# Boundary columns carry the middle of a block into the gated scan; layer 1's backward queries on VectorE; zeros for the attention keys beside the values' projection

**Trace summary.** The page is one execution under the profiler, slowest core; times in us unless marked ns, Lnnn a source line. Parts: engine busy times, 40 slices in busy tenths (PEclk is TensorE's granted clock), DMA queues, the critical chain, the costliest instruction groups (busy, mean ns, idle before and its releaser), DMA issues.

```text
span 2044.9 us, 30743 instructions; the slowest of 8 cores (2034.3 to 2044.9 us)
## 1 busy us (share of the span) xinstructions
PE 1778.9 (87%) x10556; PEld 839.1 (41%) x10556; DVE 871.9 (43%) x1588; ACT 815.2 (40%) x1514; POOL 450.7 (22%) x588
## 2 busy tenths in 40 slices
PE   2587698778999999999978768778899999999996
PEld 1233344353444444444434334435444444444442
DVE  1335799447542111322143678843765221123113
ACT  2445787447321111311145588844753111131111
POOL 1011488420000000000022369964000000000000
PEclk9789899899999999999989989979899999999998
DMA  8223011171223356343544201114420543456443
GB/s 195 74 59 59 1 22 22 31 164 24 83 42 69 69 107 137 69 76 69 128 88 100 45 1 22 22 30 114 74 83 1 84 81 59 82 114 128 70 71 96
DMA packets 52663, 146.51 MB, mean 72 GB/s; under 512 B 5024, under 2 KB 15520, under 8 KB 50464
## 3 DMA queue, kind: packets, MB, share of 16 engines
q0 software_dynamic: 26000, 89.29, 25.6%
q1 hardware_dynamic: 26512, 55.26, 9.0%
HBM read 214.91 MB, written 18.91 MB: 114 GB/s over the span
## 4 chain that ended last, share of the span: by engine, by line
PE 70%; DVE 9%; issue 8%; ACT 7%; POOL 4%; DMA 2%; DVEq 0%; ACTq 0%; SPq 0%; POOLq 0%
PE ps L690 39%; PE ps L1135 15%; PE ps L1081 5%; ACT SCR L1156 5%; PE ps L724 3%; DVE hT L1515 2%; ACT mixT L1156 2%; PE ps L1019 2%; PE ps L1057 2%; POOL SCR L494 1%; DVE SCR L1512 1%; PE ps L1059 1%; DMA lbc<-lbraw 1%; DVE SCR L1515 1%; DVE mixT L1515 1%
## 5 line engine op out<-in xcount | busy, mean ns | idle before, releaser
L690 PE MATMUL ps<-hT,WB 128*128 128x512 bf16 x4352 | 989.1, 386 | 65.1 <-DVE hT L1515 22.6
L690 PEld LDWEIGHTS ps<-hT,WB 128*128 128x128 bf16 x4352 | 423.1, 99 | 587.5 <-issue 116.0
L1156 ACT ACTIVATE SCR<-ps 128x512 f32<-128x512 f32 (+8 forms) x588 | 304.1, 533 | 624.4 <-PE ps L690 557.1
L1512 DVE TENSOR_TENSOR SCR<-SCR,ps 128x512 bf16<-128x512 f32 x176 | 121.1, 688 | 461.2 <-ACT SCR L1156 461.2
L1135 PE MATMUL ps<-SCR,WB 128*128 128x512 bf16 x1408 | 313.0, 379 | 0.0
L1156 ACT ACTIVATE SCR<-XT 128x512 bf16<-128x512 f32 x144 | 89.2, 628 | 357.2 <-DVE XT L1512 353.3
L1156 ACT ACTIVATE SCR<-SCR 128x512 f32<-128x512 f32 (+2 forms) x344 | 214.2, 643 | 31.7 <-POOL SCR L539 7.4
L1512 DVE TENSOR_TENSOR XT<-XT,ps 128x512 f32<-128x512 f32 x128 | 88.0, 688 | 316.6 <-PE ps L1135 268.1
L1135 PEld LDWEIGHTS ps<-SCR,WB 128*128 128x128 bf16 x1408 | 137.8, 98 | 166.1
L516 POOL DMA_DIRECT2D WB<-w_gu x44 | 31.5, 716 | 763.8 <-PE ps L690 672.6
L1081 PE MATMUL ps<-mixT,SCR 128*128 128x512 bf16 x512 | 120.3, 379 | 0.0
(11 more groups left out here) (115 smaller groups left out, 1616.4 us busy)
## 6 DMA issues: line engine op xcount, KB each, us to landing
WB<-w_gu POOLq DMA_DIRECT2D x44, 1024.0 KB, 8.6
WB<-w_dn POOLq DMA_DIRECT2D x32, 704.0 KB, 6.7
WB<-w_in POOLq DMA_DIRECT2D x14, 1024.0 KB, 8.9
mixT<-glu SPq DMA_DIRECT2D x32, 270.0 KB, 5.0
XT<-x SPq DMA_DIRECT2D x8, 1024.0 KB, 11.5
x_mid<-XT SPq DMA_DIRECT2D x32, 256.0 KB, 3.8
XT<-x_mid SPq DMA_DIRECT2D x8, 1024.0 KB, 9.8
out<-XT SPq DMA_DIRECT2D x32, 256.0 KB, 2.4
```

What stands on the lines that cost most here:

```text
L690: last = eng.matmul(bank[0:n, :], w[:, kc, c0:c0 + n], hT[:, kc, tb(blk)], start=kc == 0, stop=kc == KC - 1)
L1156: return eng.activation(out=out, in_=in_, func=func, **kw)
L1512: return eng.tensor_tensor(out=out, in0=a, in1=b, op=op)
```

**Starting point.**

- time before, median of 3 runs: 2049.33 us (2049.28 to 2050.59)
- profiled execution, its own time: 2046.46 us
- span of its slowest core: 2044.9 us (cores 2034.3 to 2044.9)
- busy: PE, DVE, ACT, POOL: 1778.9, 871.9, 815.2, 450.7 us
- recurrence of layer 0, of layer 1 (slices of the page): about 150 to 420 us, about 1160 to 1410 us

**Task.**

```python
def _chunk_gated_recurrence(q, k, v, g):
    """S_t = diag(exp g_t) S_{t-1} + k_t v_t^T ; o_t = S_t^T q_t, chunkwise.
    q, k, g: (B, H, T, dk) float32; v: (B, H, T, dv). Returns (B, H, T, dv)."""
    B, H, T, dk = q.shape
    dv = v.shape[-1]
    n = T // HG_CHUNK
    cs = lambda t: t.reshape(B, H, n, HG_CHUNK, t.shape[-1])
    q, k, v, g = cs(q), cs(k), cs(v), cs(g)
    b = jnp.cumsum(g, axis=3)
    q_in = q * jnp.exp(b)
    k_in = k * jnp.exp(-b)
    scores = jnp.einsum('bhncd,bhnsd->bhncs', q_in, k_in)
    mask = np.tril(np.ones((HG_CHUNK, HG_CHUNK), dtype=bool))
    scores = jnp.where(mask, scores, 0.0)
    o_intra = jnp.einsum('bhncs,bhnsv->bhncv', scores, v)
    b_last = b[:, :, :, -1:, :]
    d_state = jnp.einsum('bhncd,bhncv->bhndv', k * jnp.exp(b_last - b), v)
    decay = jnp.exp(b_last[:, :, :, 0, :])

    def step(S, inp):
        ds_n, dec_n, q_n = inp
        o_n = jnp.einsum('bhcd,bhdv->bhcv', q_n, S)
        return dec_n[..., None] * S + ds_n, o_n

    S0 = jnp.zeros((B, H, dk, dv), jnp.float32)
    _, o_inter = lax.scan(step, S0, (jnp.moveaxis(d_state, 2, 0), jnp.moveaxis(decay, 2, 0),
                                     jnp.moveaxis(q_in, 2, 0)))
    o = o_intra + jnp.moveaxis(o_inter, 0, 2)
    return o.reshape(B, H, T, dv)


def _hgrn2(q_raw, f_fwd_raw, f_bwd_raw, i_raw, g_raw, lb, norm_g):
    """Bidirectional HGRN2. Inputs (B, T, HG_DIM); lb (2, HG_DIM) lower bounds per direction."""
    B, T, _ = q_raw.shape
    heads = lambda t: t.reshape(B, T, HG_HEADS, -1).transpose(0, 2, 1, 3)
    q = heads(jax.nn.silu(q_raw.astype(jnp.float32)))
    v = heads(i_raw.astype(jnp.float32))

    def gates(z, lb_d):
        z = z.astype(jnp.float32)
        f = lb_d + (1.0 - lb_d) * jax.nn.sigmoid(z)
        k = (1.0 - lb_d) * jax.nn.sigmoid(-z)
        return heads(k), heads(jnp.log(f))

    k_f, g_f = gates(f_fwd_raw, lb[0])
    k_b, g_b = gates(f_bwd_raw, lb[1])
    flip = lambda t: jnp.flip(t, axis=2)
    o = _chunk_gated_recurrence(q, k_f, v, g_f) + \
        flip(_chunk_gated_recurrence(flip(q), flip(k_b), flip(v), flip(g_b)))
    o = o * lax.rsqrt(jnp.mean(o * o, axis=-1, keepdims=True) + EPS) * norm_g.astype(jnp.float32)
    o = o.transpose(0, 2, 1, 3).reshape(B, T, HG_DIM)
    return o * jax.nn.silu(g_raw.astype(jnp.float32))

for l in range(DEPTH):
    h = _rmsnorm(x, mix_norm_g[l])
    p = h @ w_in[l]
    hq, hff, hfb, hi, hg, nq, nk, nv, ca, cg = jnp.split(p, split_idx, axis=-1)
    y_hg = _hgrn2(hq, hff, hfb, hi, hg, lbs[l], hg_norm_g[l])
    y_na = _neighbourhood_attention(nq, nk, nv, na_rpb[l])
    y_cv = _conformer_conv(ca, cg, conv_w[l], conv_b[l], conv_ln_g[l], conv_ln_b[l])
    x = x + jnp.concatenate([y_hg, y_na, y_cv], axis=-1) @ w_out[l]
    h = _rmsnorm(x, ffn_norm_g[l])
    gt, up = jnp.split(h @ w_gate_up[l], 2, axis=-1)
    x = x + (jax.nn.silu(gt) * up) @ w_down[l]
return _rmsnorm(x, final_norm_g)
```

**Modification.** Three parts.

1. The middle is no longer a bias of the exponentials. GpSimd writes minus an eighth of the block's total into the four boundary columns of the gates' buffer, one for each tile, and the scan starts each tile from there. The boundary columns held zeros before, which were set once a layer; these memsets go. The scan now waits for the middle. In layer 1 the subtraction of the two totals, an instruction of its own before, is in the same instruction. Logarithms and subtraction leave the boundary columns out.
2. The backward queries of layer 1 are made by VectorE, between a state and a copy; those of layer 0 stay on GpSimd.
3. The zeros of Kbd, which GpSimd wrote at the start of step 16, are written after the last step, ahead of those of Vbd. TensorE waits for the keys' zeros before the attention, and for the values' zeros before the first product with the values.

```diff
--- before.py
+++ after.py
@@ -394,6 +394,10 @@
         def last_state(n):
 
             return n // 4, min(n % 4 * 4 + 3, 14)
+
+        def qin_b(l):
+
+            return h_dve if l else h_pool
 
         def xkey(l, h):
             return SET[h % 2]
...
@@ -520,24 +524,23 @@
 
                 if l and 0 <= n < 16:
                     pool.wait_ge(h_act, (l, "ln" + d, n))
-                    tt(B[n % 2], B[n % 2], EN, ALU.subtract).then_inc(*h_pool.by((l, "b" + d, n)))
-
-            def middle(l, d, n):
+                    o = 1 if d == "A" else 0
+                    tt(t4(B[n % 2], o, 128), t4(B[n % 2], o, 128), t4(EN, o, 128), ALU.subtract).then_inc(*h_pool.by((l, "b" + d, n)))
+
+            def middle(l, d, n, B):
 
                 if not 0 <= n < 16:
                     return
-                c, s = (16, 48) if d == "A" else (20, 52)
-                src = sm(s + n % 2)
+                s = 48 if d == "A" else 52
                 pool.wait_ge(h_act, (l, "ln" + d, n))
-                if n == 0:
-                    pool.wait_ge(misc, (l, "BA"))
-                if n >= 2:
-                    pool.wait_ge(h_act, (l, "ep" + d, n - 2))
+                src = mk_ap(small, s + n % 2, [[0, 4]])
+                out = c4(B[n % 2], 0 if d == "A" else 128, 129)
                 if l:
-                    tt(src, src, sm(s + 2 + n % 2), ALU.subtract).then_inc(*h_pool.by((l, "d" + d, n)))
-                    pool.wait_ge(h_pool, (l, "d" + d, n))
-                eng.tensor_scalar(out=mk_ap(small, c + n % 2, [[2, 2]]), in0=sm(56, 2), scalar1=src, scalar2=None,
-                                  op0=ALU.mult).then_inc(*h_pool.by((l, "r" + d, n)))
+                    eng.tensor_scalar(out=out, in0=src, scalar1=sm(s + 2 + n % 2), scalar2=-0.125, op0=ALU.subtract,
+                                      op1=ALU.mult).then_inc(*h_pool.by((l, "r" + d, n)))
+                else:
+                    eng.tensor_scalar(out=out, in0=src, scalar1=-0.125, scalar2=None,
+                                      op0=ALU.mult).then_inc(*h_pool.by((l, "r" + d, n)))
 
             def keys_forward(l, n):
                 if not 0 <= n < 16:
@@ -561,7 +564,7 @@
                    ALU.subtract).then_inc(*h_pool.by((l, "kinB", m)))
 
             def queries_backward(l, m):
-                if not 0 <= m < 16:
+                if l or not 0 <= m < 16:
                     return
                 pool.wait_ge(h_act, (l, "epB", m))
                 pool.wait_ge(h_dve, (l, "sq", m // 4 * 4 + 3 - m % 4))
@@ -603,12 +606,6 @@
                                   op1=ALU.mult).then_inc(*h_pool.by((l, "xB", m, j)))
 
             def step(l, i):
-                if i == 16:
-                    pool.wait_ge(h_pe, (l, "o1", 11))
-                    eng.memset(Kbd[0:64, :, :, 64:128], 0.0).then_inc(*a_pool.by((l, "K0")))
-                    pool.wait_ge(a_pool, (l, "K0"))
-                    eng.memset(Kbd[64:128, :, :, 0:64], 0.0).then_inc(*a_pool.by((l, "K")))
-                    pool.wait_ge(a_pool, (l, "K"))
                 scaled_backward(l, i - 4, 3)
                 keys_forward(l, i + 1)
                 keys_backward(l, i - 3)
@@ -616,14 +613,14 @@
                 gate_difference(l, "A", i + 2, BA, ENA)
                 scaled_forward(l, i, 1)
                 scaled_forward(l, i, 2)
-                middle(l, "A", i + 2)
+                middle(l, "A", i + 2, BA)
                 scaled_forward(l, i, 3)
                 scaled_backward(l, i - 3, 0)
                 scaled_forward(l, i + 1, 0)
                 gate_difference(l, "B", i - 2, BBf, ENB)
                 scaled_backward(l, i - 3, 1)
                 scaled_backward(l, i - 3, 2)
-                middle(l, "B", i - 2)
+                middle(l, "B", i - 2, BBf)
 
             eng.memset(zpad, 0.0).then_inc(*misc.by("zpad"))
             for n in range(3):
@@ -640,10 +637,6 @@
                 else:
                     pool.wait_ge(consts, "all")
                     pool.wait_ge(kb_in, "in")
-                for i in range(2):
-                    eng.memset(c4(BA[i], 0, 129), 0.0)
-                eng.memset(sm(56), 0.125)
-                eng.memset(sm(57), -0.125).then_inc(*misc.by((l, "BA")))
                 tt(dg, mk_ap(kb[:, B_CID:B_CID + 32], 0, [[0, 8], [0, 8], [1, 32]]),
                    mk_ap(cols[:, C_TAPS + l * 64:C_TAPS + l * 64 + 64], 0, [[8, 8], [1, 8], [0, 32]]),
                    ALU.mult).then_inc(*c_pool.by(l))
@@ -651,9 +644,6 @@
                     if i == 1:
                         if l == 0:
                             pool.wait_ge(x_h, (2, KC - 1))
-                        for k in range(2):
-                            last = eng.memset(c4(BBf[k], 128, 129), 0.0)
-                        last.then_inc(*misc.by((l, "BB")))
                         fetch(("h", l, 1))
                     elif i == 3:
                         fetch(("h", l, 2))
@@ -665,10 +655,12 @@
                         fetch(("nv", l))
                     step(l, i)
                 pool.wait_ge(h_dve, (l, "gB", 15))
-                eng.memset(Vbd[0:64, :, :, 64:128], 0.0).then_inc(*a_pool.by((l, "V0")))
-                pool.wait_ge(a_pool, (l, "V0"))
-                eng.memset(Vbd[64:128, :, :, 0:64], 0.0).then_inc(*a_pool.by((l, "V")))
-                pool.wait_ge(a_pool, (l, "V"))
+                pool.wait_ge(h_pool, (l, "xB", 15, 0))
+                for name, buf in (("K", Kbd), ("V", Vbd)):
+                    eng.memset(buf[0:64, :, :, 64:128], 0.0).then_inc(*a_pool.by((l, name + "0")))
+                    pool.wait_ge(a_pool, (l, name + "0"))
+                    eng.memset(buf[64:128, :, :, 0:64], 0.0).then_inc(*a_pool.by((l, name)))
+                    pool.wait_ge(a_pool, (l, name))
                 pool.wait_ge(h_pe, (l, "o", 15))
                 pool.wait_ge(h_dve, (l, "mix", 15))
                 for i in range(2):
...
@@ -1019,7 +1011,7 @@
                                 last = eng.matmul(bank[a * 64:(a + 1) * 64, r * 128:(r + 1) * 128], hT[:, kc, c0:c0 + 64],
                                                   w[:, kc, a * 128:(a + 1) * 128], start=kc == 0, stop=kc == KC - 1)
                     last.then_inc(*a_pe.by((l, "nv", g8)))
-                pe.wait_ge(a_pool, (l, "V"))
+                pe.wait_ge(a_pool, (l, "K"))
                 pe.wait_ge(h_act, (l, "orl", 15))
                 pe.wait_ge(h_dve, (l, "gm", 15))
                 pe.wait_ge(h_dve, (l, "on", 15))
@@ -1054,6 +1046,8 @@
                                 pe.wait_ge(a_act, (l, 0, "ln", g + 2))
                                 pe.wait_ge(a_dve, (l, 0, "mix", g + 2))
                         pe.wait_ge(a_act, (l, pr, "p", u))
+                        if u == 0:
+                            pe.wait_ge(a_pool, (l, "V"))
                         eng.matmul(Ob[:, c0:c0 + n], Vbd[:, pr, kr, :], PT[u % 4][:, 0:n], start=ki == 0, stop=end,
                                    skip_group_check=True)
                         eng.matmul(Db[:, c0:c0 + n], obd, PT[u % 4][:, 0:n], start=ki == 0, stop=end,
@@ -1245,13 +1239,12 @@
                 if n:
                     act.wait_ge(h_pool, (l, "kin" + d, n - 1))
                     act.wait_ge(h_dve, (l, "g" + d, n - 1))
-                else:
-                    act.wait_ge(misc, (l, "B" + d))
                 if n >= 2:
                     act.wait_ge(h_pool, (l, "r" + d, n - 2))
                 ci = (16 if d == "A" else 20) + n // 4
                 s = (48 if d == "A" else 52) + 2 + n % 2
-                fn(EN, B[n % 2], AF.Ln, scale=lbc[:, ci:ci + 1], bias=1.0,
+                o = 1 if d == "A" else 0
+                fn(t4(EN, o, 128), t4(B[n % 2], o, 128), AF.Ln, scale=lbc[:, ci:ci + 1], bias=1.0,
                    accum_out=sm(s)).then_inc(*h_act.by((l, "lb" + d, n)))
 
             def gate_ln(l, d, n, B):
@@ -1259,23 +1252,20 @@
                 if not 0 <= n < 16:
                     return
                 act.wait_ge(h_act, (l, ("lb" if l else "u") + d, n))
-                if n == 0:
-                    act.wait_ge(misc, (l, "B" + d))
                 if n >= 2:
                     act.wait_ge(h_pool, (l, "r" + d, n - 2))
                 s = (48 if d == "A" else 52) + n % 2
-                fn(B[n % 2], B[n % 2], AF.Ln, bias=1.0, accum_out=sm(s)).then_inc(*h_act.by((l, "ln" + d, n)))
+                b = t4(B[n % 2], 1 if d == "A" else 0, 128)
+                fn(b, b, AF.Ln, bias=1.0, accum_out=sm(s)).then_inc(*h_act.by((l, "ln" + d, n)))
 
             def scale_down(l, d, n, C, EN):
                 if not 0 <= n < 16:
                     return
                 act.wait_ge(h_dve, (l, "scan" + d, n))
-                act.wait_ge(h_pool, (l, "r" + d, n))
                 if n:
                     act.wait_ge(h_pool, (l, "kin" + d, n - 1))
                     act.wait_ge(h_dve, (l, "g" + d, n - 1))
-                c = 16 if d == "A" else 20
```

(28 more changed lines are left out.)

**Predicted.** The prediction took the two layers' recurrences to matter, with GpSimd busy 48.17 of 50 us in layer 1 and VectorE 49.84 of 50 in layer 0. Its terms, -11 - 5 + 2 = -14 us, gave 2035 us, range 2024 to 2046.

**After the run.** The edit saved 0.76% of the run time.

The changed kernel takes 2033.76 us (median; 2032.28 to 2035.16) against 2049.31 us: a ratio of 0.9924, 95% interval 0.9906 to 0.9941, 15.6 us faster. The ratios leave out executions in which a lower granted clock on one die lengthened its cores by over 1%; in the trace of the kernel with only the zeros late, cores 0 to 3 ran a little so.

What follows compares the result with a forecast made beforehand.

Steps and rivals of the forecast that it cites:

- moving the zeros: Both layers: the keys' zero memsets, on the chain of waits, go behind the last block; forecast -11 us.
- layer 1's blocks: Layer 1's recurrence: backward queries and a small subtraction leave GpSimd; 0.3 us a block over 16 blocks, forecast -5 us.
- the scan's wait in layer 0: Layer 0's recurrence: scans now wait for the middle, perhaps 0.2 us with the signal, up to 16 blocks; forecast +2 us.
- the credit: Keys' zeros, each layer: 5.5 us of 7.1 us counted as gained, since TensorE's queue takes over soon.
- 0.3 us a block: Layer 1's recurrence: expected gain of each block, with the scan's wait for the middle in the loop; 16 blocks, -5 us.
- VectorE's 12.0 us a block: Layer 1: VectorE goes from 11.3 to 12.0 us with the queries, estimated at 0.7 us, and bounds a block from below.
- The 1.32 us: Layer 1: length of the backward queries that the change takes off GpSimd.
- The feared case: Scan's wait lengthens every block, 1.2 us in layer 1, 0.3 us in layer 0: +13 us, 2062 us; unlikely, slower 0.07.

**Why the total came out as predicted and its terms did not.**

The forecast was 2035 us, faster, as a sum of three terms: 11 us from moving the zeros, 5 us from layer 1's blocks, and 2 us lost to the scan's wait in layer 0. Measured were 2033.76 us. The main cause of the gain is the move of the zeros alone: with nothing else changed the kernel is 17.4 us faster (ratio 0.9915), and with only the zeros put back the changed kernel has the old time (1.0006). Below, the recurrence of a layer is measured from its first forward scan to its last backward one, and eight blocks from the scan of backward block 3 to that of block 11.

**The zeros, forecast 11 us, measured 17.** That the two memsets of 3.5 us stood on the chain was read rightly. What was mis-sized is the credit, 5.5 us of 7.1 a layer "since TensorE's queue takes over soon". TensorE had nothing to take over with: it stood for 5.89 us in layer 0 and 7.68 us in layer 1. And the stop had a second price: behind it the granted clock was 0.50, the 1.2 GHz level, and the next 16 matmuls of 512 columns took 5.88 us in layer 0 and 5.04 in layer 1, where the same 16 take 3.61 us at 1.00. The block in which the stop stood fell from 22.4 to 14.8 us in layer 0 and from 23.6 to 14.8 us in layer 1, more than the memsets' own length. The clock has no experiment of its own; that it counts here is read from these lengths. The Trainium skill (TensorE: Matmul & The Clock Gate, "What's actually happening") names 1.2 GHz as the clock of an array that has been idle and 2.4 GHz as that of a busy one; the trace agrees, with 0.50 behind the stop of 5.89 us and 1.00 at the same place without the stop.

**The blocks of layer 1, forecast 5 us faster, measured 3 us slower.** Eight of them took 104.3 us before and 105.7 after, and the layer's recurrence 326.9 us, against 323.9 with the zeros alone. The forecast's 0.3 us a block was not added up from rows. The forecast took from GpSimd, the fullest engine (101 of 105 us), and gave to VectorE, with VectorE's 12.0 us a block as a lower bound that would not be reached. That step failed, and in both of its halves. (The 1.32 us that the forecast took off GpSimd for the queries is the mean of both layers; in eight blocks of layer 1 they took 1.16 us each.)

- The boundary columns were expected to cost, because the scan must wait for the middle. They gain: with them and the zeros, and the queries left on GpSimd, eight blocks take 99.3 us and the kernel is 24.8 us faster than before (0.9879), 7.4 us more than with the zeros alone. The intervals of the two ratios overlap, but the recurrences agree: 323.9 against 317.3 us in layer 1 and 350.3 against 348.6 in layer 0. Counted from the profile, GpSimd loses four small instructions a block and gets two: for each direction one subtraction of 0.31 us leaves, and with it part of the 0.18 us for which GpSimd stood, on average, ahead of the instruction that makes the bias (rows below). And ScalarE, which had waited 7.3 us in eight blocks for the bias before its exponentials, up to 1.0 us at a time, now waits for the scan, 0.2 us in eight blocks of the kernel with the queries on GpSimd.
- VectorE's queries were expected to pay. They pay 3.1 us where nothing else is changed, but with the boundary columns in, and in the order that the change gives GpSimd's work, they cost 9.2 us, which eats the gain. Without them VectorE was already busy 93.5 of 99.3 us. They bring it to 99.1 us and the eight blocks to 105.7. TensorE, which needs them for its scores, waits for them 14.5 us in eight blocks. That VectorE simply had no room for them is not shown, and one run speaks against it: with all three parts in and only the middle moved ahead of the scaled states in GpSimd's queue, VectorE was busy 92.9 of 100.8 us and the kernel 25.8 us faster than before (0.9874), as fast as with the queries on GpSimd in the order of the change. There ten of the sixteen small scalings in eight blocks took 0.21 or 0.37 us, where all had taken 0.78 us or more. So the order in which the two engines' instructions meet is part of the price. No run has the middle first and the queries on GpSimd, so how large a part stays open.

The 12.0 us that bounded VectorE's block came from adding 0.7 us to its 11.3 of before. The queries measured 0.75 us, but the block 99.09 / 8 = 12.4 us: what its other instructions take changed too. In eight blocks the small scaling of three columns in the forward direction rose from 1.7 to 8.0 us, from 0.21 to 1.00 us each, while the forward queries fell from 11.5 to 5.4 us; two of them had taken 3.3 us each before. The rows of the kernel before, first GpSimd's subtraction and bias, then the small scaling (busy us, mean ns | idle before, releaser):

```profile
L494 POOL TENSOR_TENSOR SCR<-SCR 128x1 f32<-128x1 f32 x16 | 5.0, 313 | 0.0
L539 POOL TENSOR_SCALAR SCR<-SCR 128x2 f32<-128x2 f32 x16 | 4.6, 289 | 2.8 <-DVE SCR L1518 1.1 <-POOL SCR L494 1.1 <-PE ps L895 0.4
```

```profile
L1518 DVE TENSOR_SCALAR SCR<-XT 128x3 f32<-128x3 f32 x8 | 1.7, 213 | 0.0
```

**Layer 0, forecast 2 us slower, measured about 1 us faster.** With the zeros alone its recurrence took 350.3 us, with the boundary columns as well 349.0. The forecast read the middle as ending 0.1 us behind the start of the scan and took that for a loss in every block. But the scan found the middle ready nearly always: 0.7 us of idle time before 9 backward scans. VectorE's busy time fell from 89.05 to 87.47 us in eight blocks.

So the total was right by luck, because errors cancel: 6 us too little for the zeros, 3 us too much lost in layer 0, and on the other side in layer 1 a gain of 5 us where 3 us were lost. From the lengths of the two recurrences, layer 0 and then layer 1: zeros -7.9 - 9.0, boundary columns -1.7 - 6.6, queries on VectorE +0.4 + 9.6, in all -15.2 us of the 15.6 measured. The +0.4 stands where the code is the same in both kernels, so it shows how closely these lengths can be read.

The feared case, a scan that lengthens every block of layer 1 by its 1.2 us, did not come in either: the scans' idle time was 3.8 us in eight blocks, less than the 8.5 us of before, when they waited for GpSimd's subtraction.

What stays open is how the 7.4 us of the boundary columns divide between GpSimd's shorter queue and ScalarE's earlier exponentials, as no run separates the two, and what the queries on VectorE cost when the middle stands first.

**What to carry to other kernels.**

Read a blocking instruction not by its own length but by what the bottleneck engine does meanwhile and right after: look for its idle time, and for the granted clock behind it. Before work goes from a full engine to one with slack, count the receiver's slack in the state that the rest of the change makes, not in the old trace, and ask which engine waits first for the result; here the same move was worth -3 us alone and +9 us in company. Then try the order before dropping the move: with all three parts kept, the middle two places earlier in GpSimd's queue made this kernel another 10 us faster. When parts of a change are separable, time them one by one: dropping one of three parts makes it another 9 us faster.

**What was not expected of the hardware.**

VectorE's scaling of 128x3 elements takes 0.21 us by itself and up to 2.01 us beside GpSimd. VectorE and GpSimd of the changed kernel, the longest case:

```profile
1297.32 2.01 DVE L1507 TENSOR_SCALAR SCR<-XT 128x3 f32<-128x3 f32 x1
```

```profile
1296.13 1.16 POOL L604 TENSOR_SCALAR SCR<-SCR 128x128 bf16<-128x128 f32 x1
1297.27 1.03 POOL L498 TENSOR_TENSOR XT<-XT 128x512 bf16<-128x512 f32 x1
1298.27 1.03 POOL L498 TENSOR_TENSOR SCR<-SCR 128x512 bf16<-128x512 f32 x1
1301.48 1.62 POOL L498 TENSOR_TENSOR XT<-XT 128x512 f32<-128x512 f32 x1 [2.17 <-DVE SCR L1504]
```

It ended at 1299.33, when GpSimd's queue ran dry at 1299.30: it was held through two whole instructions, not until the end of one. Then GpSimd in its turn had to wait 2.17 us for VectorE. The Trainium skill (SBUF — State Buffer, "Who interferes with whom") says that VectorE's scaling and copies, when they use both ports, and GpSimd's instructions exclude each other, and that the one that comes second blocks fully. The trace agrees that VectorE's scaling was held beside GpSimd's work, 0.21 against 2.01 us; that it used both ports is not to be seen in a row. The order of GpSimd's queue changes how often it happens: with the middle moved ahead of the scaled states the sixteen small scalings of eight blocks took 9.0 us instead of 16.4.
